# A two-layer transformer block with routed experts: expert rows combined on chip, output projection by column halves, router by token tiles

## The diff under test

The results of a pair are no longer scattered to HBM. ScalarE and VectorE weight the 128 rows of a pair and split them into a high and a low fp32r part, VectorE writes a 0/1 matrix that says which token each slot holds, and TensorE multiplies it by both parts: 8 products of 128 tokens by 512 columns, of two matmuls each, which VectorE adds to `X`. These products of a pair stand between the products of the pair behind it. The output projection runs over the left column half of all four token tiles and then over the right half, and the norm, the turn and the router's product are made for each token tile as it comes. The expert loads are issued at other points. The projection into the pool stage takes its tokens by tiles. The slot table is built from bf16 values, in two parts, and a second product gives each slot its weight.

```diff
+                early, late, last = ((1, 2, 0), (0, 1, 2))[l]
+                sp.wait_ge(sem("o_full"), 2 * NT * l + NT)
+                load(l, 1, early)
                 load(l, 2, 0)
+                for t in range(NT - 1):
+                    store_rows(l, t)
+
+                sp.wait_ge(sem("o_full"), 2 * NT * l + 2 * NT)
+                load(l, 1, late)
+                store_rows(l, NT - 1)
                 load(l, 2, 1)
 
+                sp.wait_ge(sem("router_full"), NT * (l + 1))
+                load(l, 1, last, (1,))
                 sp.wait_ge(sem("xn_out"), 16 * NT * (l + 1))
-                sp.wait_ge(sem("tok_T"), KD * (2 * l + 3))
                 load(l, 2, 2)
...
-                    sp.dma_start(w_out[1].rearrange("p k n -> p (k n)"), feat(w_o[1])).then_inc(sem("w_out_in"), 16)
-                sp.wait_ge(sem("moe_done"), l + 1)
-                for t in range(NT):
-                    for j in range(2):
-                        sp.dma_start(YL[t][:, j, :], y_dram[l][j * S + t * P:j * S + (t + 1) * P, :])\
-                            .then_inc(sem(f"yl_in_{t}"), 16)
+
+                    sp.wait_ge(sem("y_full"), 2 * (PAIRS - 2))
+                    for c in range(2):
...
-                def scatter(i):
-                    g, b = PAIRS * l + i, i % 2
-                    pool.wait_ge(sem("ys_act"), g + 1)
-                    pool.wait_ge(sem("ys_dve"), g + 1)
-                    pool.indirect_dma_start(
-                        out=y_dram[l], out_offset=bass.IndirectOffsetOnAxis(ap=SIDX[:, i:i + 1], axis=0),
-                        in_=YS[:, b, :], in_offset=None, bounds_check=scatter_bound, oob_is_err=False)\
-                        .then_inc(sem(f"scattered_{b}"), 16)
-
-                for i in range(4):
+                for i in range(PAIRS):
                     gather(i)
...
+
+                for half in range(2):
+                    act.wait_ge(sem("tok_T"), KD * 2 + 2 * t + half + 1)
+                    act.activation(TOK_HI[:, 4 * half:4 * half + 4, t * P:(t + 1) * P], bank(half, 4, P), ACT.Copy)\
+                        .then_inc(sem("tok_hi"), 1)
...
+                    for j in range(2):
+                        act.wait_ge(sem("y_full"), 2 * g + j + 1)
+                        act.activation(YHI[:, j * 512:(j + 1) * 512], bank(6 + j), ACT.Copy, scale=slot_w[:, i:i + 1])\
+                            .then_inc(sem("y_hi"), 1)
...
+                        done = 2 * NT * l + NT * j + t + 1
+                        c = slice(j * 512, (j + 1) * 512)
+                        dve.wait_ge(sem("o_full"), done)
+                        dve.tensor_tensor(X[:, t, c], bank(2 + t), X[:, t, c], ALU.add).then_inc(sem("o_added"), 1)
+                        dve.wait_ge(sem("o_added"), done)
+                        link(dve.tensor_tensor(XN[:, t, c], X[:, t, c], gain[:, c], ALU.mult))
...
+                        dve.wait_ge(sem("squares"), SQUARES[n] + NT + t + 1)
+                        dve.tensor_tensor(stat[:, 4 + t:5 + t], stat[:, t:t + 1], stat[:, 52 + t:53 + t], ALU.add)\
+                            .then_inc(sem("var"), 1)
+                        dve.wait_ge(sem("root"), TILES[n] + t + 1)
+                        r = stat[:, 12 + t:13 + t]
+                        link(dve.reciprocal(r, stat[:, 8 + t:9 + t]))
+                        dve.tensor_scalar(XN[:, t, :], XN[:, t, :], r, None, ALU.mult).then_inc(sem("xn"), 1)
...
+                def slot_of_token(token):
+
+                    for t in range(NT):
+                        ins = dve.tensor_scalar(HOT[:, t * P:(t + 1) * P], along[:, :], token, float(S - t * P),
+                                                ALU.subtract, ALU.is_equal)
+                    return ins
...
+                    slot_of_token(slot_tok[:, i:i + 1]).then_inc(sem("hot_ready"), 1)
+                    for j in range(2):
+                        c = slice(j * 512, (j + 1) * 512)
+                        dve.wait_ge(sem("y_hi"), 2 * g + j + 1)
+                        dve.scalar_tensor_tensor(out=YLO[:, c], in0=bank(6 + j), scalar=slot_w[:, i:i + 1],
+                                                 in1=YHI[:, c].bitcast(F32), op0=ALU.mult, op1=ALU.subtract)\
+                            .then_inc(sem("y_lo"), 1)
...
+                def combined(i, first, last):
+                    for q in range(first, last):
+                        done = 2 * NT * (PAIRS * l + i) + q + 1
+                        part = X[:, q // 2, q % 2 * 512:(q % 2 + 1) * 512]
+                        dve.wait_ge(sem("c_full"), done)
+                        dve.tensor_tensor(part, bank(3 + 2 * (q % 2)), part, ALU.add).then_inc(sem("c_added"), 1)
...
+                for n in range(2 * NT):
+                    j, t = n // NT, n % NT
+                    if j == 1:
+                        pe.wait_ge(sem("o_added"), 2 * NT * l + t + 1)
+                    for k in range(KD):
+                        if t == 0:
+                            pe.wait_ge(sem("tok_lo"), KD * 2 * l + k + 1)
+                            pe.wait_ge(sem("w_lo"), KD * 2 * l + n + k // 2 + 1)
+                        for m, (a, w) in enumerate(((TOK_HI, hi), (TOK_HI, lo), (TOK_LO, hi))):
+                            at = j * KD * 512 + k * 512
+                            ins = pe.matmul(bank(2 + t), a[:, k, t * P:(t + 1) * P], w[:, at:at + 512],
+                                            start=(k == 0 and m == 0), stop=(k == KD - 1 and m == 2))
+                        if (j, t, k) == (1, 3, 3):
+                            logits(1)
+                        if (j, t, k) == (1, 3, 5):
+                            turn_rows(2)
+                    ins.then_inc(sem("o_full"), 1)
+                    if (j, t) == (1, 1):
+                        turn_rows(0)
+                    if (j, t) == (1, 2):
+                        logits(0)
+                        turn_rows(1)
+                    if (j, t) == (1, 3):
+                        logits(2)
+                turn_rows(3)
+                logits(3)
...
-                    for t in range(NT):
-                        ins = pe.matmul(bank(5)[:, 0:E], RO[:, j, t, :], RH[:, j, t, 0, :],
-                                        start=(j == 0 and t == 0), stop=(j == 1 and t == NT - 1))
+                    for c in range(j * NT, (j + 1) * NT):
+                        for v in range(2):
+                            ins = pe.matmul(bank(5)[:, 0:E], RO[:, c, :], RH[:, v, c, :],
+                                            start=(c == 0 and v == 0), stop=(c == 2 * NT - 1 and v == 1))
                 ins.then_inc(sem("table_full"), 1)
+                pe.wait_ge(sem("slot_values"), 3 * l + 3)
+                pe.wait_ge(sem("onehots_act"), 2 * l + 2)
+                for c in range(2 * NT):
+                    ins = pe.matmul(bank(3)[:, 0:E], RO32[:, c, :], RW[:, c, :], start=(c == 0),
+                                    stop=(c == 2 * NT - 1))
+                ins.then_inc(sem("weights_full"), 1)
...
+                def combine(q):
+
+                    t, c = q // 2, slice(q % 2 * 512, (q % 2 + 1) * 512)
+                    for part in (YHI, YLO):
+                        ins = pe.matmul(bank(3 + 2 * (q % 2)), HOT[:, t * P:(t + 1) * P], part[:, c],
+                                        start=(part is YHI), stop=(part is YLO))
+                    return ins
...
+                def pair(i, before):
+                    gate(i)
+                    if before is not None:
+                        combine_pair(before, 0, 2)
+                    up(i)
+                    if before is not None:
+                        combine_pair(before, 2, 4)
                     if i + 1 < PAIRS:
                         rows_T(i + 1)
+                    if before is not None:
+                        combine_pair(before, 4, 6)
                     hidden_T(i)
+                    if before is not None:
+                        combine_pair(before, 6, 8)
                     down(i)
+
+                rows_T(0)
+                for i in range(PAIRS - 1):
+                    pair(i, i - 1 if i else None)
+                combine_pair(PAIRS - 2, 0, 8)
```

More of the change, by code:

```diff
@@ L140, in program @@
         w_out = [view(WEflat, at, KD, D) for at in OUT_AT]
+        XNT = [view(WEflat, at, KD, P) for at in (2 * RB + 3072, 2 * RB - 1024)]
         W_HI = over("WIN", 0, "weights_hi", [P, KD, D], F32R)
@@ L208, in program @@
         ORDER = ((0, 1, 2), (1, 0, 2))
-        YL = [view(HT, 0, 2, D), view(HT, 2 * D, 2, D), view(T, 0, 2, D), view(T, 2 * D, 2, D)]
         gain = view(T, 4352, D)
         gfin = MKV[:, :]
[L213 to L231, removed]
+        LG = view(T, 0, NT, GROUPS)
+        LS = view(T, 16, NT, GROUPS)
+        EG = view(T, 32, NT, GROUPS)
+        SC = view(T, 64, NT, PER_GROUP)
+        OG = view(T, 96, NT, GROUPS)
+        LE = view(T, 128, NT, E)
+        SEL = view(T, 256, NT, PER_GROUP)
+        O1 = view(T, 288, NT, PER_GROUP)
```

(152 more changed lines are left out.)

522 lines of the change are left out of this document (263 added, 259 removed).

## The program it belongs to

```python
for i in range(DEPTH):                      # 2 layers
    h = rmsnorm(x, g_mix[i])
    ...
    x = x + jnp.concatenate([mix, xa], axis=-1) @ w_o[i]
    x = x + hierarchical_moe(rmsnorm(x, g_ffn[i]), ...)
return rmsnorm(x, g_final)

def hierarchical_moe(h, ...):
    lg = t32 @ w_rg + b_rg                  # 4 groups; the best one is taken
    le = t32 @ w_re + b_re                  # 32 experts; the best two of that group
    ...
    for e in range(N_EXPERTS):              # 32
        a = silu(t @ w_gate[e]) * (t @ w_up[e])
        y = y + comb[:, e:e+1] * (a @ w_down[e])
```

## The kernel as it stood

| | before |
|---|---|
| median time | 1095.76 us |
| profiled execution, own time | 1094.99 us |
| profiled execution, span in the trace | 1093.3 us |
| TensorE busy | 858.9 us (79%) |
| VectorE busy | 306.9 us (28%) |
| ScalarE busy | 244.2 us (22%) |
| GpSimd busy | 91.9 us (8%) |
| moved by DMA | 259.16 MB, mean 237 GB/s |
| read from HBM, written to HBM | 251.94 MB, 23.20 MB |

### One profiled run, no edit

How to read it: one execution, slowest core, us unless ns; L and a number is a source line. 1 busy time by engine, 2 the same in 40 slices (tenths; PEclk the granted TensorE clock), 3 DMA queues, 4 the chain that set the end, 5 groups by cost and what they waited for, 6 DMA issues and landing times. The chain is left out here.

```text
span 1093.3 us, 12604 instructions
## 1 busy us (share of the span) xinstructions
PE 858.9 (79%) x4984; PEld 573.5 (52%) x4984; DVE 306.9 (28%) x621; ACT 244.2 (22%) x534; POOL 91.9 (8%) x181
## 2 busy tenths in 40 slices
PE   5987899998956999777770398989857999778760
PEld 3675656667824555444440287868624555444430
DVE  4133256653242111110102712722240111011015
ACT  5133145542021111110103401522111111011012
POOL 3000010000001111011002000000002111110000
PEclk9996599999986999999996599959978999999995
DMA  9400000006096999999998200330295999999945
GB/s 343 189 1 1 0 1 1 0 1 250 0 390 231 418 419 420 421 417 420 422 418 276 97 1 1 150 120 1 100 403 222 419 421 419 420 419 421 422 180 231
DMA packets 49286, 259.16 MB, mean 237 GB/s; under 512 B 13744, under 2 KB 14800, under 8 KB 23888
## 3 DMA queue, kind: packets, MB, share of 16 engines
q1 hardware_dynamic: 39792, 241.56, 54.4%
q0 software_dynamic: 9440, 16.84, 4.3%
HBM read 251.94 MB, written 23.20 MB: 252 GB/s over the span
## 5 line engine op out<-in xcount | busy, mean ns | idle before, releaser
L1471 PE MATMUL bank<-WE,T 128*64 128x256 f32 x1408 | 161.6, 386 | 26.7 <-DMA WE<-in_w_expert_up_dram 13.0
L1471 PEld LDWEIGHTS bank<-WE,T 128*64 128x64 f32 x1408 | 105.9, 139 | 88.9 <-issue 30.6
L1484 PE MATMUL bank<-WE,T 128*64 128x512 f32 x352 | 80.4, 598 | 16.3 <-ACT T L776 14.7
L1073 DVE TENSOR_TENSOR T<-bank,T 128x256 f32<-128x256 f32 x32 | 13.6, 425 | 269.2 <-ACT T L769 269.2
L1471 PE MATMUL bank<-WIN,T 128*64 128x256 f32 x640 | 75.8, 393 | 16.6 <-DMA WIN<-in_w_expert_gate_dram 10.9
L1336 PE MATMUL bank<-ident,XN 128*128 128x128 f32 x144 | 31.4, 358 | 62.6 <-DVE XN L874 43.3
L1471 PEld LDWEIGHTS bank<-WIN,T 128*64 128x64 f32 x640 | 49.5, 141 | 46.4 <-issue 18.2
L769 ACT ACTIVATE T<-bank 128x256 f32<-128x256 f32 x32 | 12.3, 385 | 258.2 <-PE bank L1471 258.2
L511 POOL DMA_INDIRECT expert_rows<-T,SIDX x32 | 32.1, 1004 | 409.9 <-DVE T L1080 409.9
L1336 PEld LDWEIGHTS bank<-ident,XN 128*128 128x128 f32 x144 | 22.4, 202 | 81.5 <-DVE XN L874 45.9
L502 POOL DMA_INDIRECT HT<-xn_rows,GIDX x32 | 32.7, 1022 | 350.7 <-DVE GIDX L1060 334.5
(11 more groups left out here) (257 smaller groups left out, 1250.5 us busy)
## 6 DMA issues: line engine op xcount, KB each, us to landing
WE<-in_w_expert_gate_dram SPq DMA_DIRECT2D x44, 1024.0 KB, 22.9
WE<-in_w_expert_up_dram SPq DMA_DIRECT2D x44, 1024.0 KB, 24.0
WE<-in_w_expert_down_dram SPq DMA_DIRECT2D x44, 1024.0 KB, 24.6
WIN<-in_w_expert_gate_dram SPq DMA_DIRECT2D x20, 1024.0 KB, 25.3
WIN<-in_w_expert_up_dram SPq DMA_DIRECT2D x20, 1024.0 KB, 25.9
XN<-in_w_expert_down_dram SPq DMA_DIRECT2D x20, 1024.0 KB, 24.0
WE<-in_w_o_dram SPq DMA_DIRECT2D x2, 4096.0 KB, 30.5
xn_rows<-XN SPq DMA_DIRECT2D x8, 512.0 KB, 14.6
```

What stands on the lines that cost most here:

```text
L1073: dve.tensor_tensor(SG, bank(2 + i % 2)[:, FE:2 * FE], SG, ALU.mult).then_inc(sem("a_ready"), 1)
L1471: ins = pe.matmul(out_[half(e), :], XGT[:, b, k, half(e)], units[e][:, k * FE:(k + 1) * FE], start=(k == 0), stop=(k == KD - 1))
L1484: ins = pe.matmul(bank(6 + j)[half(e), :], AT[:, k, half(e)], units[e][:, k * D + j * 512:k * D + (j + 1) * 512], start=(k == 0), stop=(k ...
```

## On the chip

The kernel now needs 1.1% more time.

The kernel takes 1107.12 us, the median of 4 runs (1106.34 to 1108.02), against 1096.08 us before: a ratio of 1.0111 with a 95% interval of 1.0076 to 1.0145. It is slower by 1.1%.

What follows compares the result with a forecast made beforehand. The prediction took TensorE to set the pace of the expert pairs, just above the transfers. Its terms, 44 - 22 - 13 - 30 = -21 us, led to 1075 us, between 1044 and 1100.

Steps and rivals of the forecast that it cites:

- the overlap ahead of them: Output projection to first gate product: norm, turn and router of three tiles under the second column half, 15 us gained per layer.
- The step on the pace of a pair: Expert stage: 16 added matmuls lengthen a pair 3.6 us to about 16.1 us, TensorE sets the pace; 22 us more per layer.
- the head start of the full ring: Expert stage: weights already loaded at its start let layer 0 take about 236 us for 16 pairs; after the change worth nothing.
- The two limits that it named: Expert stage: TensorE at 12.49 us a pair with weights there, the transfers at 15.7 us once the ring is dry.
- The strongest way to the other side: Expert stage: VectorE's eight adds hold TensorE, a pair takes 17.5 us, about 1117 us in all; slower by over 1% given 0.16.
- this table too small to count: Slot table built from bf16 values: its gain was taken as too small to count, with no figure given.
- The steps on what comes behind the last pairs: Behind each layer's last pair: scatter and read-back go, gaining 22 us in layer 0 and about 13 us in layer 1.

Runs made afterwards that it cites:

- the kernel without the drain: The changed kernel with the last pair run like the others, pair 14's combine standing between pair 15's products: 1091.33 us, ratio to before 0.9969.

## Afterwards

### Why the prediction was wrong

The prediction was 1075 us, between 1044 and 1100; measured were 1107.12 us.

The main cause of the measured outcome is the combine on TensorE. With the combine alone undone, scatter and read-back put back and the rest of the change kept, the kernel takes 1075.12 us, 32 us less; with only half of the combine's matmuls left out it takes 1073.42 us. Cut by cut in the two traces, the combine makes the 32 pairs 70.2 us longer (35.7 and 34.5 us in the two layers) and gives back 37.6 us behind the last pairs (25.5 and 12.2 us). The rest of the change gains about 21 us, 12.2 us of it between the projections and the first gate products, which is why the sum is a loss of only 11 us. Two terms of the forecast carry the miss: the pairs cost 66 us instead of 44, and the overlap ahead of them came to 12 us instead of 30.

The step on the pace of a pair was right in its mechanism and too small in its size. It said that the 16 added matmuls make TensorE the limit, that the head start of the full ring is then worth nothing, and that this costs 22 us in each layer; measured were 33 us. Three terms were mis-sized.
- The pair: 16.40 us instead of 16.1, the sum of 12.49 us (12.48 by the trace) and 16 matmuls of 0.23 us (3.7 us by these figures, put at 3.6). With VectorE's adds cut to 32 columns a pair takes 15.86 us, so waits on the adds come to 0.54 us. The four blocks of the combine then take 4.26 us, 0.27 us for a matmul, as the first of each block takes longer. The pair's other products take 11.60 us, less than 12.48: TensorE's wait for ScalarE ahead of the down product, 0.64 us of a pair with the scatter put back, is nearly gone now that a block stands there. So the matmuls and the waits were put too low, 3.6 us for 4.8, and the rest of the pair too high; that the sum came within 0.3 us is in part luck. Over 16 pairs the 0.3 us are about 5 us in each layer.
- The last pair: it is run alone, behind the combine of pair 14, and took 21.9 and 20.6 us instead of 16.4. With only this put right, the expert stages came to 261.0 us each, 6.1 and 4.8 us shorter. The prediction had not counted it, though the diff shows the order.
- The stage before: 233.9 us by the trace, where 236 us were read from the slices.

The two limits that it named are both there. Before, TensorE takes 12.48 us for each of the first pairs, with the weights there, and the transfers pace the later ones at 15.7 to 16.7 us. The new pace of 16.40 us happens to equal the later one, so nothing is lost there: six steps from pair to pair in the middle of layer 0 take 98.2 us with the combine and 98.5 us with the scatter put back. The loss lies in the first eight steps, 29.2 us, and in the last one, 6.4 us. The Trainium skill, "Perfetto Trace Analysis", section "Optimization Strategy", says that the most contended engine can change over the time of a kernel; the trace agrees, with TensorE as the limit in the first six or seven steps, at 12.5 us, and the DMA from then on.

The strongest way to the other side was told as VectorE holding the combine, at 17.5 us for a pair. That is not what happened: the waits on it were 0.54 us. (By the prediction's own figures 17.5 us would give about 1119 us, not 1117: 44 us more in each layer, less the 65 us of gains.) The time came out on that side because the terms above were put too low and the gain of the overlap too high.

The step that failed outright is the overlap of the norm and router with the second column half of the output projection. It was to gain 30 us in the two layers; from the projection to the first gate product 12.2 us were gained (5.6 and 6.7 us), and not by the overlap. The prediction had three of four token tiles done under the second half. In the trace the turns of three tiles and the router's products of two run between the projection's matmuls, and they take TensorE's time: in layer 0 the projection grew from 44.8 to 51.2 us. Behind it come the router's products of the third tile and the whole chain of the last, as TensorE's part shows (layer 0, after the change; the first row is the second tile, inside the projection):

```profile
300.48 1.87 PE L1554 MATMUL bank<-WR,WE 128*128 128x36 f32 x16
...
309.91 3.60 PE L1554 MATMUL bank<-WR,WE 128*128 128x36 f32 x16 [3.81 <-DVE WE L1016]
...
316.14 3.60 PE L1554 MATMUL bank<-WR,WE 128*128 128x36 f32 x16 [0.88 <-DVE WE L1016]
```

The same 16 matmuls that took 1.87 us inside the projection take 3.60 us behind it, after TensorE had stood idle for 3.8 us; the clock granted from 306 to 336 us is 0.54, of full speed, near the lower of its two levels (1.2 and 2.4 GHz). So the router's products end 64.9 us after the start of the projection, and before the change they ended after 63.0 us (63.8 and 61.9 us in layer 1): the overlap cost 1.9 us in each layer. What was gained lies behind them, in routing and gather: in layer 0 24.34 us before and 16.87 us after. Of these 7.5 us, 2.7 us are the product that makes the slot table, now from bf16 values; first before the change, then after it:

```profile
328.08 3.62 PE L1454 MATMUL bank<-T 128*128 128x32 f32 x16 [2.15 <-DVE T L1026]
```

```profile
327.83 0.91 PE L1601 MATMUL bank<-T 128*128 128x32 bf16 x16 [2.30 <-DVE T L1115]
```

The prediction had held this table too small to count; layer 1 shows the same 2.7 us. This part is read from the traces; no run took it apart. The prediction had also put the end of the projection near 301 us and the way from there to the first gate product at almost 40 us; by the trace they are 300.0 and 42.5 us.

The steps on what comes behind the last pairs were right in sign, and too small in layer 0: 22 us were forecast and 34.3 us came; in layer 1, 13 us were forecast and 13.3 us came. With the scatter put back 8.8 us of the 34.3 are still gained, ahead of a pool projection that now takes its tokens by tiles; the other 25.5 us are the combine's.

The pool stage was left out of the sum, and cost 7.0 us. Its projection grew from 45.0 to 50.3 us, with the tiles' turns between its matmuls; the kernel with the scatter put back has them too, and shows 6.0 us in that stage.

The forecast sum was 44 - 22 - 13 - 30 = -21 us; measured are 65.9 - 34.3 - 13.3 - 12.2 + 7.0 = +13.1 us, and with -0.3 us of the stretch ahead the +12.8 us of the span.

### What to carry to other kernels

A stage that starts with its buffers full has two limits one behind the other: the engine first, the transfers later. Work that is moved from the transfers to the engine is paid in full while the buffers last; behind that it is free only as far as the engine's new pace stays at that of the transfers (here 16.40 us against a mean of 16.4 us for the later pairs). So price it against the pace of each part, not against the mean of the stage or the engine's idle share. Look also at the first and the last round of an interleaved loop, where the work that should fill gaps stands alone: here that was 11 us, as much as the whole measured loss.

### What the runs showed of the hardware

Inside a run of them, an fp32r matmul of 128 rows by 512 columns follows the one before it after 0.23 to 0.24 us at a granted clock near 1, whether the stationary operand is weights or a 0/1 matrix; 16 of them are 3.7 to 3.8 us, and 4.26 us where they stand in four blocks between other products. The Trainium skill, "TensorE: Matmul & The Clock Gate", section "Back-to-back issue gap", has N / 2.4 + 2.5 ns as the gap of an isolated matmul at the higher clock, 216 ns for 512 columns, an estimate of 3.5 us for the 16, and about 131 ns in a stream of weight loads and matmuls. The streams of this trace are close to the first figure and not to the second; for them the measurement decides.

The transfers of the expert weights kept up with 15.24 us for a pair, at 406 GB/s, when no scatter ran beside them and half of the combine was left out; with the scatter beside them they paced a pair at 15.5 to 17.5 us, at 421 GB/s with the scattered rows among them. That the scatter is what slows them is read from these two kernels; no run changed it alone.

The stretch ahead of the first projection, whose program does not differ, took 254.9 us in the profiled run of the whole change and 249.3 us in that of the kernel without the drain. By 78 us the two stand 0.9 us apart, by 131 us 5.8 us. The granted clock there differed, as the same stretches of the two show (length, engines, then the clock), first of the whole change, then of the kernel without the drain:

```profile
60.00:92.00 32.00, 26.75 (x111) 19.71 (x110) 12.09 (x28) 8.41 (x27) 0.00 (x0) 0.89 0.00 1
92.00:132.00 40.00, 31.69 (x126) 26.98 (x125) 10.05 (x20) 11.19 (x37) 0.00 (x0) 0.56 0.00 0
```

```profile
60.00:92.00 32.00, 26.06 (x120) 19.65 (x120) 13.81 (x31) 8.93 (x25) 0.00 (x0) 1.00 0.00 1
92.00:132.00 40.00, 31.62 (x122) 24.49 (x123) 9.54 (x19) 10.99 (x38) 1.36 (x4) 0.62 0.00 0
```

0.89 and 0.56 stand against 1.00 and 0.62. In these stretches TensorE has gaps, and the two runs of one and the same code come out some 5 us apart there; that the clock is the cause is likely and not shown. A difference of that size is to be looked for stretch by stretch before it is put down to an edit.
